# Four seams of a two-layer decoder kernel: weight splits, own scores, state loads and last rows in another order

## The diff under test

1. In the gate product (`z_act`, first pair) ScalarE makes two high halves before the second spread of channel 14 and two more before the first spread of channel 15. Before, both spreads of 14 came first and the first spread of 15 stood between the second and third high half.
2. The own scores of the first half of the samples move from the start of the key stage into the last turn of the head loop, ahead of the last head's output; VectorE takes that turn's modulation part first.
3. The conv state is loaded by eight transfers of half the size, one behind each of eight weight loads, instead of four behind four.
4. At the end ScalarE scales the first 1536 columns of the sample rows and starts their transfer on its own queue.

```diff
@@ -911,6 +911,10 @@
                     pe.wait_ge(s_ownc, 1)
                 if h in (1, 3, 5, 7):
                     ada_sum(pe, 12 + h // 2, 12 + h // 2, M1)
+                if h == HEADS:
+                    pe.wait_ge(ada_done, 16)
+                    pe.wait_ge(s_pb, HEADS)
+                    own_scores(pe, 0)
                 if h:
                     prompt_out(pe, h - 1)
                 if h < HEADS and h % 2:
@@ -991,6 +995,8 @@
                 if h == 0:
                     own_take(dve, 1)
                     mask_q(dve, 0)
+                if h == 8:
+                    ada_home(dve, 15, 15, M1)
                 if h in (3, 6, 8):
                     va_out(dve, h // 3 if h < 8 else 3)
                 if h in (1, 3, 5, 7):
@@ -1003,7 +1009,7 @@
                         prompt_take(dve, h - 1)
                 else:
                     prompt_take(dve, h - 1)
-                if h in (2, 4, 6, 8):
+                if h in (2, 4, 6):
                     ada_home(dve, 11 + h // 2, 11 + h // 2, M1)
 
 
@@ -1096,9 +1102,6 @@
                 act.activation(PT[0:32, b, 8, :], PS[0:32, M1, 0:P], ACT.Copy).then_inc(s_ptc, 1)
 
         def k_pe(pe):
-            pe.wait_ge(ada_done, 16)
-            pe.wait_ge(s_pb, HEADS)
-            own_scores(pe, 0)
             for u in range(8):
                 for c in range(4):
                     pe.wait_ge(x_rdy[c], need(17 + u, c))
@@ -1655,7 +1658,7 @@
         def state_turn(pe, f):
             t, g = f // 4, f % 4
             if f == 0:
-                pe.wait_ge(st_ld, 64)
+                pe.wait_ge(st_ld, 128)
                 pe.wait_ge(ada_done, A_AB)
             if f == 1:
                 pe.wait_ge(acc_free, JO + P_AB - 1)
@@ -1936,10 +1939,11 @@
                 p = P_Z + z
                 if z == 0:
                     spread(act, 14, 0)
-                    spread(act, 14, 1)
                 for c in range(4):
                     hi(act, 4 * p + 4 + c)
                     if z == 0 and c == 1:
+                        spread(act, 14, 1)
+                    if z == 0 and c == 3:
                         spread(act, 15, 0)
                     if z == 6:
                         for k in range(4 * c, 4 * c + 4):
@@ -2111,6 +2115,10 @@
             act.wait_ge(f_tr, 11)
             dst, src, rows, rt = row_view(10)
             act.activation(dst, src, ACT.Identity, scale=RT[0:rows, rt:rt + 1]).then_inc(f_end1, 1)
+            act.activation(YROW[2][:, 0:1536], YROW[2][:, 0:1536], ACT.Identity, scale=RT[0:NS * DS, 2:3]).then_inc(f_end1, 1)
+            act.wait_ge(f_end1, 3)
+            act.wait_ge(f_end0, 4)
+            act.dma_start(ys_v, YROW[2]).then_inc(s_fin, 16)
 
         def row_copy_out(act, f):
             act.wait_ge(f_tr, f + 1)
@@ -2149,7 +2157,6 @@
             dve.wait_ge(f_tr, 12)
             dst, src, rows, rt = row_view(9)
             dve.tensor_scalar(dst, src, RT[:, 0:1], None, ALU.mult).then_inc(f_end0, 1)
-            dve.tensor_scalar(YROW[2][:, 0:1536], YROW[2][:, 0:1536], RT[0:NS * DS, 2:3], None, ALU.mult)
             dst, src, rows, rt = row_view(11)
             dve.tensor_scalar(dst, src, RT[0:rows, 2:3], None, ALU.mult).then_inc(f_end0, 1)
 
@@ -2212,12 +2219,12 @@
             sp.wait_ge(g_avst, 16)
             for i in range(135, 144):
                 w_load(sp, i)
-                if 136 <= i < 140:
+                if i >= 136:
                     if i == 136:
                         sp.wait_ge(s_hl, 2 * KC)
-                    t, m = (i - 136) // 2, 4 * (i % 2)
-                    sp.dma_start(STROW[t][:, m:m + 4], state_conv[0, 4 * t:4 * t + 4].rearrange(
-                        "s w (k c) -> (s w) k c", c=2 * P)[:, m:m + 4]).then_inc(st_ld, 16)
+                    t, m = (i - 136) // 4, 2 * (i % 4)
+                    sp.dma_start(STROW[t][:, m:m + 2], state_conv[0, 4 * t:4 * t + 4].rearrange(
+                        "s w (k c) -> (s w) k c", c=2 * P)[:, m:m + 2]).then_inc(st_ld, 16)
             for s in range(16):
                 d = s // 2
                 load_pair(sp, P_AB + s, cin_v, 256 * d + D * (1 - s % 2))
@@ -2239,8 +2246,6 @@
             sp.dma_start(yp_v[0:P, 1536:D], YROW[0][:, 1536:D]).then_inc(s_fin, 16)
             sp.wait_ge(f_end1, 2)
             sp.dma_start(yp_v[P:2 * P, 1536:D], YROW[1][:, 1536:D]).then_inc(s_fin, 16)
-            sp.wait_ge(f_end0, 4)
-            sp.dma_start(ys_v, YROW[2]).then_inc(s_fin, 16)
             sp.wait_ge(s_fin, 6 * 16)
 
         @block.tensor
```

## What the kernel has to compute

```python
# layer 0: gMLP mixer (A) and MoBA attention over a paged cache (B)
ya, q, k, v, z, _ = ab_project(h, ab_w_in, ...)
yb = moba(q, k, v, cache, page_table, slopes) * silu(z)
x = x + gate * (concatenate([ya, yb]) @ ab_w_out)
# layer 1: Conformer convolution (C), 31 taps, depthwise
a, b, z = split(h @ c_w_in, 3)
glu = a * sigmoid(b)
full = concatenate([prev_state, glu])            # 30 rows of state ahead of the new ones
y = conv31(full, conv_w) + conv_b
y = silu(layernorm(y, ln_g, ln_b)) * silu(z)
x = x + gate * (y @ c_w_out)
# the end
y = rmsnorm(x, final_norm_g)
```

## The kernel as it stood

| what | value |
|---|---|
| time, median of 3 runs | 1196.4 us (1196.28 to 1196.41) |
| profiled execution | 1197.29 us, span 1195.6 us, mean granted clock 0.996 |
| TensorE busy | 1168.9 us, 98% |
| VectorE, ScalarE, GpSimd busy | 688.7, 573.9, 421.6 us |
| one matmul of the products (L319) | 295 ns mean, one issued each 0.13 us |
| one low half on GpSimd (L310) | 2424 ns |
| one high half on ScalarE (L305) | 1055 ns |

### Profiler output for the unedited kernel

How to read it: one execution, slowest core, us unless ns; L and a number is a source line. 1 busy time by engine, 2 the same in 40 slices (tenths; PEclk the granted TensorE clock), 3 DMA queues, 4 the chain that set the end, 5 groups by cost and what they waited for, 6 DMA issues and landing times.

```text
span 1195.6 us, 28248 instructions
## 1 busy us (share of the span) xinstructions
PE 1168.9 (98%) x11595; PEld 1098.8 (92%) x11595; DVE 688.7 (58%) x1334; ACT 573.9 (48%) x736; POOL 421.6 (35%) x243
## 2 busy tenths in 40 slices
PE   9899999999999999999999999999999999999997
PEld 7899999999888887887889999999999999999997
DVE  4544544645545657434455549499999994782112
ACT  4533332233344445323333228677777775584443
POOL 1175656200010013000000002466677769506773
PEclk9999999999999999999999999999999999999998
DMA  9999999999998979999999999485766545455542
GB/s 337 302 352 329 345 349 363 366 379 336 331 309 294 310 263 293 333 362 317 344 374 314 336 251 316 160 297 183 240 206 227 162 149 181 141 172 159 159 141 97
DMA packets 242658, 325.17 MB, mean 272 GB/s; under 512 B 12436, under 2 KB 162788, under 8 KB 242116
## 3 DMA queue, kind: packets, MB, share of 16 engines
q1 hardware_dynamic: 218412, 284.60, 72.0%
q10 hardware_dynamic: 22470, 32.94, 8.3%
q0 software_dynamic: 1648, 5.82, 1.4%
HBM read 317.96 MB, written 7.06 MB: 272 GB/s over the span
## 4 chain that ended last, share of the span: by engine, by line
PE 80%; DMA 7%; DVE 5%; SPq 4%; ACT 1%; issue 1%; ACTq 0%; POOL 0%; DVEq 0%; POOLq 0%
PE PS L316 18%; PE PS L319 17%; PE PS L320 17%; PE PS L418 5%; DMA XR<-in_ada_w 5%; PE PS L1049 4%; PE PS L712 3%; PE PS L714 3%; PE PS L713 3%; PE PS L1309 2%; DVE PS L1837 2%; SPq L396 2%; PE PS L1076 2%; DMA WRAW<-in_ab_w_out 1%; DMA XR<-in_cache_b_k 1%
## 5 line engine op out<-in xcount | busy, mean ns | idle before, releaser
L316 PE MATMUL PS<-HH,WHI 128*128 128x288 f32 x1792 | 541.3, 302 | 6.8 <-POOL WLO L310 2.6
L319 PE MATMUL PS<-HL,WHI 128*128 128x288 f32 x1792 | 528.9, 295 | 0.2 <-issue 0.2
L320 PE MATMUL PS<-HH,WLO 128*128 128x288 f32 x1792 | 529.1, 295 | 0.0
L310 POOL TENSOR_TENSOR WLO<-WRAW,WHI 128x1024 fp32r<-128x1024 f32 x155 | 373.4, 2424 | 330.7 <-ACT WHI L305 330.1
L305 ACT ACTIVATE WHI<-WRAW 128x1024 fp32r<-128x1024 f32 x272 | 284.2, 1055 | 344.9 <-PE PS L320 210.3
L316 PEld LDWEIGHTS PS<-HH,WHI 128*128 128x128 f32 x1792 | 337.3, 188 | 23.0 <-issue 18.6
L319 PEld LDWEIGHTS PS<-HL,WHI 128*128 128x128 f32 x1792 | 337.4, 188 | 0.0
L320 PEld LDWEIGHTS PS<-HH,WLO 128*128 128x128 f32 x1792 | 337.1, 188 | 0.3 <-issue 0.3
L310 DVE TENSOR_TENSOR WLO<-WRAW,WHI 128x1024 fp32r<-128x1024 f32 x117 | 144.3, 1236 | 153.9 <-ACT WHI L305 153.4
L1837 DVE SCALAR_TENSOR_TENSOR PS<-ACTS,CWT,PS 128x288 f32<-128x288 f32 x448 | 192.5, 515 | 4.2 <-ACT PS L1822 3.4
L712 PE MATMUL PS<-HH,WHI 128*128 128x288 f32 x384 | 115.3, 300 | 3.5 <-ACT ACTS L733 2.3
(11 more groups left out here) (289 smaller groups left out, 905.4 us busy)
## 6 DMA issues: line engine op xcount, KB each, us to landing
XR<-in_ada_w SPq DMA_DIRECT2D x192, 512.0 KB, 9.2
WRAW<-in_c_w_in SPq DMA_DIRECT2D x96, 512.0 KB, 3.7
XR<-in_cache_b_k SPq DMA_DIRECT2D x128, 256.0 KB, 6.0
XR<-in_cache_b_v SPq DMA_DIRECT2D x128, 256.0 KB, 5.9
WRAW<-in_ab_w_in ACTq DMA_DIRECT2D x62, 512.0 KB, 7.1
WRAW<-in_ab_w_in SPq DMA_DIRECT2D x50, 512.0 KB, 7.6
WRAW<-in_ab_w_out SPq DMA_DIRECT2D x32, 512.0 KB, 9.9
WRAW<-in_c_w_out SPq DMA_DIRECT2D x32, 512.0 KB, 3.5
```

The lines of the kernel that those rows point to most:

```text
L310: eng.tensor_tensor(WLO[:, c], WRAW[:, c], WHI[:, c].bitcast(F32), ALU.subtract).then_inc(w_lo[c], 1)
L316: first = pe.matmul(out, whi, HH[:, k, :], start=start, stop=False)
L319: pe.matmul(out, whi, HL[:, k, :], start=False, stop=False)
L320: return pe.matmul(out, wlo, HH[:, k, :], start=False, stop=stop)
```

## A guess before measuring

TensorE, busy for 98% of the span, was taken to bound the kernel. Gains of 0 + 0.8 + 0.9 + 0.5 = 2.2 us gave 1194.2 us, range 1192.3 to 1195.6.

## Measured

Run time stayed within half a per cent, down by 0.22%.

The changed kernel takes 1194.46 us (median of 21 runs, 1192.19 to 1198.63) against 1197.37 us of the kernel before in the same comparison (21 runs, 1195.19 to 1205.41). The ratio is 0.9978, 95% interval 0.9968 to 0.9988: by the ratio 2.6 us less, between 1.4 and 3.8 (the two medians lie 2.9 us apart).

A forecast was written before the change was run, and what follows sets the result against it.

The forecast's parts named there:

- the gate product: Order of ScalarE's spreads and splits: second pair's 2.6 us wait goes but reappears at pair three, 2.7 us long; gain 0.
- the own scores: End of head loop: own scores fill the wait for the last head's copy, the 1.0 us modulation wait goes; about 0.8 us.
- the state loads: A 1.1 us wait came from a weight load behind four state transfers; half those bytes now behind it: 0.9 us gained.
- the last rows: End of kernel: ScalarE scales rows and starts the sample rows' transfer near 1190.7 rather than 1191.3: 0.5 us gained.
- The clock: Gate product, pair three: after the wait TensorE likely runs at half clock, costing 1.7 us; if it holds, 1.7 us won.
- cache transfers: After the own scores' move: transfers of the cache were just in time later, so that gain was put at about 0.8 us.
- way to a slower kernel: State parts land after TensorE asks at second norm, stall with half clock, pair three waits too: about 1199 us; slower 0.05.

## Afterwards

### Why the sum was near, and which of its terms missed

**The outcome and its cause.** The changed kernel is 2.6 us faster (ratio 0.9978, interval 0.9968 to 0.9988). The gain comes from the own scores and the state loads together: with both put back and the rest kept, the kernel took 1196.90 us beside 1196.62 of the kernel before, ratio 1.0004 (0.9992 to 1.0016). With the gate product's order alone put back it kept most of the gain, ratio 0.9984 (0.9970 to 0.9998). The forecast was 1194.2 us: 1196.4 us of the kernel before, less 0 + 0.8 + 0.9 + 0.5 = 2.2 us for the gate product, the own scores, the state loads and the last rows. That 1194.2 lies so close to the measured 1194.46 is in part luck: two of the four terms missed in substance and a third in size, their errors offset each other in part, and the kernel before took 1197.37 us in the comparison, 1.0 us more than in the three runs that the forecast started from.

**The gate product, forecast 0: right.** The forecast said that the 2.6 us wait would come back one pair later, behind the second spread of channel 15, and that the clock would halve there again. (A pair is 256 output columns, whose weights ScalarE splits into high halves and GpSimd into low ones; a spread is ScalarE's copy of a channel chunk for the convolution's taps.) So it did: 2.56 us, against 2.7 forecast, until TensorE starts the third pair at 990.85, when GpSimd's low half ends, and some 16 matmuls run at 0.24 us. From the first matmul behind the short gap near 950 us to the last row sums it takes 230.45 and 230.37 us with the old order, and 230.34, 230.32 and 230.36 with the new one in the three traces with as many slow matmuls. With two high halves of the third pair also made ahead of that spread it takes 226.04, 4.3 us less, with TensorE busy and at clock 1.00 from 974 to 996 us, and that kernel took 1191.20 us beside 1195.52. So the wait was moved, not removed, by a program order that makes ready work stand behind a spread that waits for VectorE's taps. The Trainium skill, "PSUM — Partial Sum Buffer", section Engine vs sequencer instructions, calls the queues of ScalarE, VectorE and GpSimd strict FIFO (first in, first out). By that rule, the traces agree: ScalarE sat idle for 0.70 us until 984.40, and made the third pair's halves only from 987.26, behind the spread.

**The clock, a term that isn't fixed.** The forecast gave it 1.7 us as likely. After the same wait of 2.6 us, five traces have about 16 matmuls at half clock (1.2 GHz), one has some 25 (granted clock 0.83 on the mean from 980 to 1000 us), and one has none. From 950 us to the last row sums they took 230.3 to 230.5 us, 231.6 and 228.8: the slow matmuls cost 1.5 us with 16, 2.8 with 25. The Trainium skill, "TensorE: Matmul & The Clock Gate", section What's actually happening, says of the slow matmuls at a kernel's start that their number varies between runs of one kernel. The traces show the same after a wait, with 0, some 16 and some 25 behind one and the same order of the gate product.

**The own scores, forecast 0.8: measured 1.0.** Two waits of TensorE at the end of the head loop, 0.6 and 1.0 us, are gone, and one of 0.6 is new: with the own scores moved ahead, the last head's output ends just before the page transposes, which need its bank copied out by VectorE. 1.6 - 0.6 = 1.0. From the last modulation sum of the head loop to the first page transposes it takes 10.25 or 10.26 us in all five traces with the change and 11.26 or 11.27 in all three without. The forecast took off 0.2 us for cache transfers that would swallow some of it; the traces don't show that: the key and value stages took 304.3 to 304.7 us with it, 304.3 to 305.4 without.

**The state loads, forecast 0.9 as a fixed gain: wrong in kind.** The forecast read the 1.1 us wait before as the price of a weight load held up behind four state transfers, and gave 0.9 of it back in every execution. The cause was read rightly: the weight load landed 14.74 us after its issue, and 14.28 in one more trace with four transfers. But a wait of that length was an event of that execution. From the first modulation sum of the output product to the second norm it took 108.44 us before, but with four transfers again it took 106.53, 106.53 and 106.95 us in three more traces, and with eight 106.53 in all four. So the gain is 1.9 us in one trace of four, 0.4 in one, none in two. What eight parts do in every trace is to give room: ScalarE's high half of the late chunk comes 79.2 us after the stage's first modulation sum in all four traces with eight, and it waits for TensorE instead of for the transfer. With four it comes after 80.8, 80.8, 82.1 and 83.5 us, and the stage takes 106.53, 106.53, 106.95 and 108.44 us: where the high half is later, TensorE waits, and where it is early enough, the state loads cost nothing. The failed step was to take a wait seen once for one that every execution has. The forecast's way to a slower kernel, state parts that land after TensorE asks for them at the second norm, did not happen: in the trace after, the last part's load starts at 709.06 and none needs more than 10.8 us, and TensorE asks at 731.5.

**The last rows, forecast 0.5 gained: 0.4 lost.** The forecast set the end by the start of the last transfer. That start did come earlier, 4.50 us behind the start of the last transposes instead of 5.32, but the DMA engines are 92 to 104% busy with output rows in the 2 us after it. From the last transposes to the end it took 9.62 us before, 9.59 with the old order put back (together with the four state transfers), and 9.81 to 10.23 in six traces with the new one. The transfer from ScalarE's queue landed after 5.1 us. The failed step was to let the start of a transfer set the end of the kernel while other transfers still fill the DMA engines. The Trainium skill, "DMA: Bandwidth & Descriptors", section Issuing engines are not separate DMA queues, says that transfers of all engines run on the same 16 DMA engines and that a second issuer saves only the time to start them; by that rule, the traces agree, since the start moved ahead and the end did not. What the extra 0.4 us is made of stays open: the traces show that with the new order the DMA engines still move data at a share of 0.24 from 1193 to 1194 us, in the last 1.5 us of the kernel.

**What stays open.** The traces give 1.0 us for the own scores in each of them and 0 to 1.9 for the state loads, less 0.4 at the end: between 0.6 and 2.5 us. The timed gain, 1.4 to 3.8 us, overlaps this but its middle is above. How the gain divides between the two parts in the times isn't settled, and the times give the own scores more than the 1.0 us of the traces: with only the own scores put back the ratio was 1.0002 (0.9987 to 1.0016), with only the state loads put back 0.9990 (0.9973 to 1.0008), and with the state loads and the last rows put back 1.0001 (0.9987 to 1.0014).

### What to carry to other kernels

When a wait is ended by work that stands behind a blocking instruction in an engine's program order, follow the same queue one buffer turn further before counting the gain: here the same spread pattern held the next pair, and the gain was zero until both were moved. A wait seen in one profile may be an event of that execution, as the state loads' 1.1 us was; look at a second trace, and at how much room the stage has, before it goes into a sum. At the end of a kernel, look at the share of the DMA engines first: where it is full, an earlier start of one transfer doesn't bring the end nearer.

### What the runs showed of the hardware that wasn't expected

The clock fell while TensorE's row was busy, in the last row sums, whose outputs are one column wide: 24 of them took from 2.47 to 3.37 us in the eight traces, granted clock 0.69 and then 0.50 from 1182 us on in the changed kernel's trace, and this moved the end by up to 0.9 us whatever the kernel:

```profile
1182.00:1183.00 1.00, 1.00 (x9) 0.69 0.00 0
1183.00:1184.00 1.00, 1.00 (x6) 0.50 0.00 0
```

The first stage, which no variant touches, took 310.9 to 316.2 us up to the same instruction, and TensorE's waits for the modulation weights in it added up to 3.7 us in the trace with the shortest start and 7.4 in that with the longest. And the label "issue" covers more than one thing: a wait of 2.56 us that ended with GpSimd's low half, and one of 1.89 us near 905 us that ended in the same way, behind weights that landed late.
